# Nine page tiles, memory weights in pieces, and a new order of loads in a hybrid decoder trunk

**Profile.** The page is one execution under the profiler, slowest core; times in us unless marked ns, Lnnn a source line. Parts: engine busy times, 40 slices in busy tenths (PEclk is TensorE's granted clock), DMA queues, the critical chain, the costliest instruction groups (busy, mean ns, idle before and its releaser), DMA issues.

```text
span 3340.2 us, 53166 instructions; the slowest of 8 cores (3272.6 to 3340.2 us)
## 1 busy us (share of the span) xinstructions
PE 2320.6 (69%) x17879; PEld 1419.7 (43%) x17879; DVE 1430.1 (43%) x3168; ACT 1300.3 (39%) x2678; POOL 682.6 (20%) x726
## 2 busy tenths in 40 slices
PE   1867866878756559568666666586866876666667
PEld 0445533456533224334444444343434444444443
DVE  0445322354214431454545555424264555555534
ACT  1444221343112423433555555422353455555532
POOL 0530433431323124000222212100000122222200
PEclk7888887888878679779888988898988989888888
DMA  7673877864877378433565656421324356665524
GB/s 188 118 132 72 153 154 135 158 130 83 153 138 147 88 159 152 115 81 100 147 161 151 155 139 161 113 61 24 64 63 108 92 161 162 159 162 143 146 53 111
DMA packets 210631, 416.55 MB, mean 125 GB/s; under 512 B 25904, under 2 KB 157240, under 8 KB 205112
## 3 DMA queue, kind: packets, MB, share of 16 engines
q0 software_dynamic: 103504, 159.00, 31.9%
q1 hardware_dynamic: 106864, 254.15, 23.0%
HBM read 478.84 MB, written 93.53 MB: 171 GB/s over the span
## 4 chain that ended last, share of the span: by engine, by line
PE 45%; DMA 20%; DVE 12%; issue 10%; ACT 9%; SPq 3%; POOL 1%; another core or an unknown queue 0%; DVEq 0%; ACTq 0%; POOLq 0%
PE psF L863 32%; DMA s_pgt<-pg_s 7%; DMA s_wsl<-pg_s 3%; DMA s_wsl<-wout 3%; DVE s_hT L1491 2%; PE psF L1236 2%; PE psF L1221 2%; PE psF L1222 2%; ACT s_Pb L1432 2%; DMA qn_s<-s_qst 2%; DVE s_st L1722 2%; DMA s_wsl<-wb 2%; PE psF L1160 1%; ACT s_mP L1335 1%; DVE s_mP L1544 1%
## 5 line engine op out<-in xcount | busy, mean ns | idle before, releaser
L844 POOL DMA_INDIRECT s_pgt<-cache,s_idx x552 | 550.8, 998 | 1363.5 <-PE psF L863 649.6
L863 PE MATMUL psF<-s_mixT,s_wsl 128*128 128x412 bf16 (+2 forms) x2464 | 511.0, 367 | 146.3 <-DMA s_wsl<-wout 103.4
L863 PE MATMUL psF<-s_hT,s_wsl 128*128 128x412 bf16 (+1 forms) x2800 | 533.9, 353 | 74.5 <-DMA s_wsl<-wb 27.4
L1432 ACT ACTIVATE s_Pb<-psF,s_st 128x1024 bf16<-128x1024 f32 (+7 forms) x384 | 318.9, 866 | 302.3 <-DVE s_st L1726 167.1
L1722 DVE TENSOR_REDUCE s_st<-psF 128x1 f32<-128x1024 f32 (+7 forms) x384 | 339.0, 910 | 224.6 <-PE psF L1224 82.0
L863 PEld LDWEIGHTS psF<-s_hT,s_wsl 128*128 128x128 bf16 x2800 | 282.8, 102 | 315.1 <-issue 121.9
L863 PEld LDWEIGHTS psF<-s_mixT,s_wsl 128*128 128x128 bf16 x2464 | 254.0, 105 | 369.4 <-issue 214.1
L1497 DVE SCALAR_TENSOR_TENSOR s_mixT<-s_th,psF 128x412 bf16<-128x412 f32 (+1 forms) x240 | 140.2, 584 | 387.2 <-ACT s_th L1322 321.9
L1221 PE MATMUL psF<-s_kT,s_qnr 128*128 128x512 bf16 (+3 forms) x640 | 241.8, 378 | 31.7 <-ACT s_Pb L1432 28.1
L1293 ACT ACTIVATE s_hT<-s_xT 128x412 bf16<-128x412 f32 (+1 forms) x160 | 86.5, 547 | 430.2 <-DVE s_xT L1559 411.3
L1322 ACT ACTIVATE s_th<-psF 128x412 f32<-128x412 f32 (+1 forms) x240 | 123.6, 515 | 316.0 <-PE psF L863 232.7
(11 more groups left out here) (197 smaller groups left out, 3017.6 us busy)
## 6 DMA issues: line engine op xcount, KB each, us to landing
s_pgt<-pg_s SPq DMA_DIRECT2D x130, 576.0 KB
pg_s<-s_pgt SPq DMA_DIRECT2D x96, 576.0 KB
s_wsl<-pg_s SPq DMA_DIRECT2D x62, 576.0 KB
s_wsl<-wout POOLq DMA_DIRECT2D x16, 768.0 KB
s_pgt<-cache,s_idx POOLq DMA_INDIRECT x552
s_v<-v_s SPq DMA_DIRECT2D x16, 516.0 KB
s_wsl<-memw POOLq DMA_DIRECT2D x8, 1024.0 KB
s_wsl<-wm POOLq DMA_DIRECT2D x8, 1024.0 KB
```

The source lines that it names most:

```text
L844: po.indirect_dma_start(out=pg_ap(c)[:, g * ROW:(g + 1) * ROW], out_offset=None, in_=cache_d[:, :], in_offset=bass.IndirectOffsetOnAxis(id ...
L863: ins = pe.matmul(out, a, b, start=(first and i == 0), stop=(final and i == len(pairs) - 1))
L1432: act.activation(out=Pb[:, i % 2, half * 1024:half * 1024 + n], in_=src, func=AF.Exp, bias=st[:, a + 2:a + 3], scale=1.0).then_inc(*mark(' ...
```

**Starting point.**

| what | before |
| --- | --- |
| time, median of 3 runs (lowest to highest) | 3319.29 us (3308.22 to 3339.89) |
| the profiled execution's own time | 3341.51 us |
| its span, slowest of 8 cores (all cores) | 3340.2 us (3272.6 to 3340.2) |
| granted TensorE clock, mean of the cores | 0.854 to 0.865 |
| busy: PE, DVE, ACT, POOL | 69%, 43%, 39%, 20% |
| chain that ended last: PE, DMA, DVE, issue, ACT | 45%, 20%, 12%, 10%, 9% |
| same chain, DMA into page tiles s_pgt / s_wsl | 7% / 3% |
| same chain, DMA of wout / wb | 3% / 2% |
| TensorE idle before hT products, most of it for wb | 74.5 us, of it 27.4 us |
| HBM read, written | 478.84 MB, 93.53 MB |

**Reference program.**

```python
for l in range(DEPTH):                       # 4 layers: 0, 1 are A, 2, 3 are B
    if l == N_A_LAYERS:                      # one shared latent key/value side for the B layers
        ckv_new, krope_new = shared_latent_kv(x, pos, g_kv_in, w_kv_down, g_kv_latent)
        ...                                  # samples: the paged cache (128 pages of 128 rows) goes ahead of it
    h = rmsnorm(x, g_norm[l])
    if l < N_A_LAYERS:
        u, gate_t, q_m, gate_m = jnp.split(h @ w_in_a[l], ...)
        tok = pool_mix(u_ext, pos, w_pool_grp[l], pool_scale[l])   # trailing windows 2/4/8/16, 4 groups
    else:
        c_q, gate_t, q_m, gate_m = jnp.split(h @ w_in_b[j], ...)
        tok = mla_mix(c_q, pos, ckv_all, krope_all, ...)           # 8 heads, causal, keys 128 + 64
    mem_o = mem_attend(q_m, mem_k[l], mem_v[l])                    # 256 memory tokens, 4 heads
    # mem_k, mem_v of the prompt: rmsnorm(mem_prompt, g_mem[l]) @ w_mem_k[l], @ w_mem_v[l]
    x = x + jnp.concatenate([tok * silu(gate_t), mem_o * silu(gate_m)], -1) @ w_out[l]
return rmsnorm(x, g_final), ...              # and the pool states, the latents, mem_k and mem_v
```

**Modification.**

- Nine page tiles: four `pg` and five `px`, the latter over the weight slots and the end of the hT area, where the transposed probabilities `PTb` go from four buffers to two. The last seven tiles use a list of their own (`RING_END`).
- Memory weights come in eight pieces of 1024 columns, in the tails of the weight slots (columns 3072 to 4095), for layer 0 also in three quarters of slot 1; `wkT` comes in two such pieces.
- In an A layer the sample's u product `vs`, and `u31`, stand ahead of the pooling's `v` and `band` products, so both weight slots are given back sooner. The memory attention units go at another pace.
- At the start, wm of layer 0 and x's first chunk are loaded before the memory; norm and the `qm` products of layer 0 are mixed with the memory products.
- In attention `pT` comes only after `V`; `pX` only after `T`. The value weights of `fin` go to the free key buffer at unit 114. Query staging `qst` has four buffers, was three.
- `early_loads` puts a load behind the last step that frees any part of its place.

```diff
+RING = [('pg', 0), ('pg', 1), ('pg', 2), ('pg', 3), ('px', 0), ('px', 1), ('px', 2), ('px', 3), ('px', 4)]
+RING_END = {121: ('px', 1), 122: ('px', 2), 123: ('px', 3), 124: ('px', 0), 125: ('pg', 0), 126: ('pg', 1), 127: ('pg', 2)}
+def ring_slot(i):
+    return RING_END.get(i, RING[i % 9])
...
+    def wload(src, idx, n, also=()):
         w = claim('wsl', rot('wsl', 2))
-        add('wload', src=src, idx=idx, n=n, w=w)
+        if n > 3072:
+            w.tail = claim('wtl', w.s)
+        add('wload', src=src, idx=idx, n=n, w=w, also=over.pop(0) if over else list(also))
+        return w
+    def tload(src, idx, where=None):
+        w = claim(*(where or ('wtl', rot('wtl', 2))))
+        add('wload', src=src, idx=idx, n=1024, w=w, also=over.pop(0) if over else [])
         return w
...
+    first_places = [('wtl', 1), ('wq', 0), ('wq', 1), ('wq', 2)]
     def memproj(l):
...
-        w = wload('memw', (l, 0), 4096)
-        for h in range(4):
-            add('mk', l=l, h=h, w=w, ps=bank(2), kf=claim('kf', h % 2))
-            yield
-        add('wdone', w=w)
-        w = wload('memw', (l, 1), 4096)
-        for kt in range(2):
-            add('mv', l=l, kt=kt, w=w, ps=bank(2), kf=claim('kf', kt))
-            yield
-        add('wdone', w=w)
+        for n in range(8):
+            w = tload('memw', (l, n // 4, n % 4), first_places[n % 4] if l == 0 else None)
+            add(('mk', 'mv')[n // 4], l=l, h=n % 4, w=w, ps=bank(2), kf=claim('kf', n % 2))
+            add('wdone', w=w)
+            if n < 7:
+                yield
...
     def a_layer(l):
...
-        back = memory_units(l, 3.3, 1, True)
+        back = memory_units(l, 4.2, 2, True)
...
+                if c == 0:
+                    add('vs', l=l, g=g, w=wa, ps=bank(), spT=spT)
+                    add('wdone', w=wa)
+            add('u31', l=l, g=g, w=wb, ps=bank(), u=claim('u31', g % 2))
+            add('wdone', w=wb)
             for tt in range(0, 16, 2):
                 add('v', l=l, g=g, tt=tt, ps=bank())
-            add('u31', l=l, g=g, w=wb, ps=bank(), u=claim('u31', g % 2))
-            add('wdone', w=wa)
-            add('wdone', w=wb)
...
     def out_product(l):
...
-                if dp == 0 and c == 4:
+                if dp == 0 and c in (0, 4):
                     next(mp, None)
...
     def attention(l, j):
         def pgload(i):
-            s = i % 6
-            c = claim('pg', s) if s < 4 else claim('wsl', s - 4)
+            c = claim(*ring_slot(i))
...
-        for i in range(6):
+        for i in range(4):
+            pgload(i)
+        kvload(1)
+        for i in range(4, 9):
             pgload(i)
         while direct:
             direct_piece()
-        kvload(1)
...
-            st['PT', i] = claim('PT', i % 4)
+            st['PT', i] = claim('PT', i % 2)
...
-        def sample(after):
+        def sample(place):
             k, part = divmod(ss['part'], 4)
-            if ss['part'] >= ss['acc'] or k >= 32 or (part == 1) != after:
+            if ss['part'] >= ss['acc'] or k >= 32 or place not in ((0, 1), (2,), (1,), (0, 1))[part]:
                 return
...
-                    t = 4 * k + 6 + b
+                    t = 4 * k + 9 + b
...
-            sample(False)
+            sample(0)
             if i > 1:
                 OT(i - 2)
             if i > 0:
                 V(i - 1)
-            sample(False)
+            sample(1)
             direct_piece()
             Tt(i)
-            sample(True)
+            sample(2)
             direct_piece()
+            if i == 114:
+                kvc['vl'] = claim('kv', 0)
+                add('vlload', kv=kvc['vl'])
...
-        w = wload('wvl', (), 2048)
-        add('fin', j=j, l=l, ps=[fixed(7) for _ in range(2)], w=w)
-        add('wdone', w=w)
+        add('fin', j=j, l=l, ps=[fixed(7) for _ in range(2)], w=kvc['vl'])
+        over.extend([[tiles[i] for i in (116, 121, 122, 123)]] * 4)
...
+    add('setup')
+    w = wload('wm', (0, 0), 4096)
+    add('xload', c=0)
     first = memproj(0)
     next(first)
+    for c in range(1, 5):
+        add('xload', c=c)
+    add('sq', tag=0, c=0)
+    norm(0, 0)
     for c in range(5):
-        add('xload', c=c)
+        if c < 4:
+            add('sq', tag=0, c=c + 1)
+        for h in range(4):
+            add('qm', l=0, h=h, c=c, dst=h, w=w, wo=h * 128, ws=512, ps=bank())
+            if c and h % 2:
+                next(first)
+            elif c == 0 and h == 3:
+                next(first)
+        if c < 4:
+            norm(0, c + 1)
+    add('wdone', w=w)
     for _ in first:
         pass
     mover['on'] = True
...
-    PTb = sb("PTb", [128, 4, 16, 128], BF16, HT + 16416)
+    PTb = sb("PTb", [128, 2, 16, 128], BF16, HT + 16416)
+    px = [sb("px%d" % i, [128, PGW], BF16, MISC - (5 - i) * 4608) for i in range(5)]
```

More of the change, by code:

```diff
@@ L52, in __init__ @@
     def __init__(self, buf, s, n, before):
-        self.buf, self.s, self.n, self.before = buf, s, n, before
+        self.buf, self.s, self.n, self.before, self.tail = buf, s, n, before, None
 class Step:
@@ L123, in hold_movers @@
         mover['on'] = False
-    def wload(src, idx, n):
+    over = []
+    def wload(src, idx, n, also=()):
         w = claim('wsl', rot('wsl', 2))
-        add('wload', src=src, idx=idx, n=n, w=w)
+        if n > 3072:
[5 more added lines that the diff above has]
+        add('wload', src=src, idx=idx, n=1024, w=w, also=over.pop(0) if over else [])
         return w
@@ L189, in memory_columns @@
     def memory_columns(l, qdst):
[L190 to L193, removed]
-        add('wdone', w=w)
-        w = wload('wm', (l, 1), 4096)
+        if l:
+            w = wload('wm', (l, 0), 4096)
+            for c in range(5):
+                for h in range(4):
+                    add('qm', l=l, h=h, c=c, dst=qdst + h, w=w, wo=h * 128, ws=512, ps=bank())
+            add('wdone', w=w)
+        w = wload('wm', (l, 1), 4096, first_pieces[5:8] if l == 0 else ())
         for c in range(5):
@@ L201, in a_layer, with between @@
     def a_layer(l):
-        add('enter', name=('mem', l))
         spT = add('spT', l=l, sp=claim('spT', 0))['sp']
         memory_columns(l, 0)
-        back = memory_units(l, 3.3, 1, True)
-        def between():
-            next(back, None)
+        add('enter', name=('mem', l))
+        back = memory_units(l, 4.2, 2, True)
+        past = [0]
+        def between(kind):
+            past[0] += COST[kind]
+            while past[0] >= 10:
+                past[0] -= 10
+                next(back, None)
         for gi, g in enumerate(GROUPS):
@@ L215, in a_layer @@
                 add('wp', l=l, g=g, kq=kq, w=wa, ps=bank())
-                between()
+                between('wp')
             wb = wload('wb', (l, g), 4096)
@@ L222, in a_layer @@
                     add('gate', l=l, c=c, dst=2 * g + oc, w=wb, wo=2048 + oc * 128, ws=256, ps=bank())
-                    between()
-            add('vs', l=l, g=g, w=wa, ps=bank(), spT=spT)
+                    between('gate')
+                if c == 0:
[3 more added lines that the diff above has]
+            add('wdone', w=wb)
             for tt in range(0, 16, 2):
                 add('v', l=l, g=g, tt=tt, ps=bank())
-                between()
-            add('u31', l=l, g=g, w=wb, ps=bank(), u=claim('u31', g % 2))
-            add('wdone', w=wa)
-            add('wdone', w=wb)
+                between('v')
             for q in range(4):
@@ L233, in a_layer @@
                     add('band', l=l, g=g, oc=oc, q=q, ps=bank())
-                    between()
+                    between('band')
             add('bands', l=l, g=g, ps=bank())
@@ L398, in attention @@
         while ss['part'] < 128:
-            sample(ss['part'] % 4 == 1)
+            sample((0, 2, 1, 0)[ss['part'] % 4])
         OT(127)
-        w = wload('wvl', (), 2048)
-        add('fin', j=j, l=l, ps=[fixed(7) for _ in range(2)], w=w)
-        add('wdone', w=w)
+        add('fin', j=j, l=l, ps=[fixed(7) for _ in range(2)], w=kvc['vl'])
+        over.extend([[tiles[i] for i in (116, 121, 122, 123)]] * 4)
         add('end', name=('ph', l))
@@ L407, in b_layer @@
         j = l - 2
-        add('enter', name=('lat', 0) if j == 0 else ('mem', 3))
+        if j == 0:
+            add('enter', name=('lat', 0))
         w = wload('wcq', (j,), 3072)
@@ L413, in b_layer @@
         memory_columns(l, 4)
+        if j:
+            add('enter', name=('mem', 3))
         back = memory_units(l, 4.5, 2, j == 0)
@@ L417, in between @@
             next(back, None)
+        tails = [tload('wkT', (i,)) for i in range(2)]
         wn = wload('wqn', (j,), 3072)
@@ L423, in b_layer @@
             for h in range(8):
-                add('qn', j=j, h=h, c=c, w=wn, ps=bank(2 if c == 4 else 1), st=claim('qst', rot('qst', 3)))
+                add('qn', j=j, h=h, c=c, w=wn, ps=bank(2 if c == 4 else 1), st=claim('qst', rot('qst', 4)))
                 between()
+            if c == 4:
```

(82 more changed lines are left out.)

51 lines of the change are left out of this document (30 added, 21 removed).

**After the run.** New time over old: 0.9057, so faster.

The changed kernel takes 2997.86 us median (2979.63 to 3013.26, 4 runs) against 3313.76 us (3290.99 to 3339.89, 4 runs) for the kernel before: ratio 0.9057, 95% interval 0.8953 to 0.9161. The forecast, 3134 us with a range of 3040 to 3245, had the direction right and the size too small: about 316 us are gone, not 185.

A forecast was written before the change was run, and what follows sets the result against it. The prediction held that no engine is full and that waits in the loop count, with the page stage on its path. From 3319 us it took 150 and 90, added 55: about 3134 us, range 3040 to 3245.

The forecast's parts named there:

- half of the waits for weights: Waits for wout, memory weights and wb, 182 us: taking their loads off the path was to save half, 90 us.
- 55 us given back: Loss set against the gains: more loads meeting at the same time, and short evictions and stores from the pieces, 55 us.
- Loading x ahead of the memory: At the start, x ahead of the memory was to fill the wait; about 26 us of the 90 us for weights.
- The smaller reorderings: Smaller changes of order in the kernel, counted as zero.
- half of 303 us: Attention loops: of 199 us page-tile waits and 104 us waits for page exponentials, half was to shorten the loops, 150 us.
- the 199 us of page waits: Attention loops: TensorE's waits for page tiles, 137.0 + 62.2 us, were to vanish with nine tiles instead of six.
- the 104 us of waits for the page exponentials: Attention loops: most of TensorE's 103.7 us in 62 waits was to vanish with transposes behind the prompt's value product.
- The single moment the halving rested on: At 1600 us TensorE had waited 3.84 us for a page, but ScalarE wrote the next unit's probabilities until 1599.98.
- The other side: Rival: TensorE-VectorE-ScalarE chain holds the loop, page waits become Pb waits, kernel ends at 3360 us; slower by over 1% 0.03.

**Why the prediction was wrong.**

**The outcome.** The kernel went from 3313.76 to 2997.86 us because two kinds of load no longer stop TensorE. Nine page tiles instead of six bring some 170 us: with six tiles put back, the two attention loops took 574.9 and 568.7 us instead of 484.4 and 485.7 us, and the whole kernel 3140 to 3165 us. The memory weights in pieces bring about 105 us: with whole loads put back in layers 1 to 3, the three stages of output products that carry them took 105.3 us more on core 0 and the kernel 3093 to 3133 us. Some 28 us lie between the loops and the output products. The forecast was 3134 us, with a range down to 3040 us. On core 0, 317.3 us are gone where the forecast had 185 us: the loops gave 157.0 us (150 forecast), everything outside them 160.3 us (90 less 55, so 35, forecast). So nearly all of the miss lies outside the loops.

**The step that failed first: half of the waits for weights.** TensorE's waits for wout, memory weights and wb, 182 us, were counted at half, 90 us. Outside the loops core 0 gained 160 us in all, in spite of a start that lost time. In the stages of output products nothing stood in TensorE's list that it could have done instead of the product with the late weight. So each us of wait was a us of time, and more: in the first of these stages 34.9 us of waits went, and 6.5 us of TensorE's busy time besides, since after a wait its products ran slower (6.79 us for 24 of them at a granted clock of 0.64 after 12.58 us of standing, 4.38 us before it at 1.00). On this the Trainium skill (TensorE: Matmul & The Clock Gate, HAM oscillation) says that a long enough wait for DMA between two batches of products makes the next batch begin at the throttled rate, which adds a penalty to the wait itself. The trace agrees, with a granted clock of 0.83 in this stage with the waits and 0.97 without.

Not all of the 182 us went: 40.3 us of these waits are left on the slowest core, and the wait for wb is 20.1 us where it was 27.4 us, so the step was also wrong in taking its load off the path. Waits that the forecast did not list fell as well: for the normalised memory rows (memn) from 42.4 to 12.7 us, and for the gate weights (wgt) from 22.0 us to none.

**The step that failed second: 55 us given back.** More loads at the same time and short stores were to cost 55 us. No run shows it in these stages: the first output stage moved 207 GB/s instead of 147 GB/s and became 44.8 us shorter. The only stage that lost time, the first layer with the start (9.4 us), is one where the forecast counted a gain.

**The start.** Loading x ahead of the memory was to fill some 26 us of wait. It made the first pooling product 22.8 us later than before (174.1 against 151.3 us), and the old start in the changed kernel brought it to 144.7 us. Norms and q products in turn, chunk by chunk, made TensorE wait about 6.2 us for VectorE's norm on each chunk, and the second half of the weights wm had to wait for the memory pieces (8.9 us).

**What was counted as zero.** The smaller reorderings stood at nothing. On core 0 the first layer gained 13.4 us from its first pooling product on, the second layer 15.8 us, the heads of the third and fourth 6.7 and 13.1 us. With the whole memory loads put back the second layer still took 301.1 us (300.1 us in the changed kernel, 315.9 us before), so its gain does not come from the pieces. In that layer the wait for the weights wa, 7.6 us before, is gone, and TensorE's busy time is 6.5 us less. In each head a wait of about 9 us for the gate weights wgt is gone.

**The loops: the sum was near by luck.** 150 us were forecast as half of 303 us; the medians of the loops give 169 us. But the 199 us of page waits were worth over four fifths of their length, and the 104 us of waits for the page exponentials next to nothing: with the transposes ahead of the value product again, cores 4 to 7 took 2.3 us more in one loop and 0.9 us less in the other. Two errors of opposite sign met. The single moment the halving rested on, where ScalarE finished 0.35 us ahead of a late page, said something of one wait out of 62. Summed over one loop, taking away 113.6 us of page waits brought only 39.0 us of waits for ScalarE's probabilities Pb. The forecast also left out the clock: in the loop it rose from 0.89 to 0.94 with the stalls gone, and on a core with complete records 25.9 us of the 85.3 us gained in a loop are shorter busy time of TensorE.

**The other side.** The forecast's rival was that page waits would only change into waits for Pb, at 3360 us. That did happen to a third of the page waits, and to all of the waits for the page exponentials: with the transposes ahead of the value product again, 23.4 us more of that wait stood against 24.4 us less of two others.

**What stays open.** The new order in the first two layers and in the heads of the last two was read from the traces, not tried alone. Seven or eight page tiles were not tried. The 12 to 16 us behind each loop are put down to the value weights, which held a weight slot before and now lie in the key buffer: before, wout was issued only behind the product that used them, and the first output products then stood 14.8 and 11.8 us for it; with the slots given back late again, the stretch grew by no more than 2 us. The move of the value weights was not tried alone.

**What to carry to other kernels.**

Count a wait for a load in full where the stage has nothing else for the engine to do, and add the slower products behind it; halve only where a trace shows another chain close behind, and judge that over the whole stage and not at one moment. A wait for another engine's result inside a loop of several chains, as for the page exponentials here, may be worth nothing, for the loop waits for the same engine one step later. A small load that sits in a weight slot can hold back a large one: look at when the next load is issued, not only at what is waited for. Interleaving at the start is no gain when each step then waits for a norm that could have run ahead.

**What the runs showed of the hardware.**

- After one page wait of 5.20 us the granted clock was 0.55 over the next 5 us and 1.00 after that. The eleven value products behind it took 1.40 us; twelve ahead of it had taken 0.87 us.
- The span's mean clock rose from 0.862 to 0.901 on core 0 though more work was done per us: it rose most in the stages that lost their stalls (0.84 to 0.97 in the first output stage; 0.91 to 0.94 in the first loop).
- Core 0 took 207 GB/s in the first output stage (DMA share 1.04) with TensorE at a granted clock of 0.97. In the same stretch the other seven cores took 194 to 205 GB/s at 0.94 to 0.97.
